# Gate units of a merge computed inside the attention stage before it

### What is the reference?

```python
proj = h @ w_in                      # among it q_m and gate_logits (3 x 1024)
...
sc_m = jnp.einsum('bqhd,bmhd->bhqm', q_m, k_m).astype(jnp.float32) * (M_HEAD_DIM ** -0.5)
p_m = jax.nn.softmax(sc_m, axis=-1).astype(v_m.dtype)
o_m = jnp.einsum('bhqm,bmhd->bqhd', p_m, v_m)
...
branch = jnp.einsum('nbsw,nwd->nbsd', ys, w_branch)
gates = jax.nn.sigmoid(gate_logits.reshape(b, s, N_BRANCH, D_MODEL))
merged = jnp.einsum('bsnd,nbsd->bsd', gates, branch)
x = x + merged @ w_out
```

### Which lines change?

Six gate units, (7, 0..3, 1), (1, 0, 2) and (1, 2, 2), are computed in the memory attention, each as two pieces of four matmuls, a piece between two steps. They are written to the two banks of pair 1, so that the scores have pair 0 alone, and step n's scores wait for the Exp of step n - 1. DVE copies each unit as float32 to memory of weights that are no longer used; ACT reads it there in the merge. The same memory later receives tiles of x, whose loads wait for that read. The weight block of the gates of dc 7, branch 1 is loaded first in the stage.

```diff
             def pe_scores(n):
-                if n >= 2:
-                    pe.wait_ge(at_p.s, b_p + n - 1)
-                pe_score_pass(steps[n], pairs[n % 2]).then_inc(at_s.s, 1)
+                if n >= score_pairs:
+                    pe.wait_ge(at_p.s, b_p + n - score_pairs + 1)
+                pe_score_pass(steps[n], pairs[n % score_pairs]).then_inc(at_s.s, 1)
...
-                        act.activation(out=pT[n % NP][:, :, lo:hi], in_=pairs[n % 2][:, :, lo:hi], func=AF.Exp, scale=float(scale)).then_inc(at_p.s, 1)
+                        act.activation(out=pT[n % NP][:, :, lo:hi], in_=pairs[n % score_pairs][:, :, lo:hi], func=AF.Exp, scale=float(scale)).then_inc(at_p.s, 1)
...
+        spare = [wb[k][:, 2 * a:2 * a + 2, 0:512].rearrange("p a n -> p (a n)").bitcast(F32) for k in range(2) for a in range(4)]
+        ahead = [(7, tc, 1) for tc in range(4)] + [(1, 0, 2), (1, 2, 2)]
+        ahead_in = [4, 5, 6, 7, 0, 1]
+
+        def gates_ahead(freed):
+            b0 = fl_mm.b
+
+            def pe_ahead():
+                for k, (dc, tc, n) in enumerate(ahead):
+                    bank = pairs[1][:, k % 2, :]
+                    for kc in range(8):
+                        if kc % 4 == 0:
+                            yield 0.85 + 0.1 * (2 * k + 1 + kc // 4)
+                        if kc == 0:
+                            if k == 0:
+                                pe.wait_ge(freed[0], freed[1])
+                            if k >= 2:
+                                pe.wait_ge(fl_out.s, b0 + k - 1)
+                            pe.wait_ge(fl_w.s, 3 if dc == 7 else 4)
+                        inst = pe.matmul(bank, lhsT=wg[1][:, n, kc, :], rhs=hT[:, kc, tc * 512:(tc + 1) * 512], start=(kc == 0), stop=(kc == 7), skip_group_check=True)
+                    inst.then_inc(fl_mm.s, 1)
+
+            def dve_ahead():
+                for k in range(len(ahead)):
+                    yield 0.85 + 0.1 * (2 * k + 3)
+                    dve.wait_ge(fl_mm.s, b0 + k + 1)
+                    dve.tensor_copy(out=spare[ahead_in[k]], in_=pairs[1][:, k % 2, :]).then_inc(fl_out.s, 1)
+
+            def leave():
+                fl_mm.b += len(ahead)
+
+            return {"pe": pe_ahead(), "dve": dve_ahead()}, leave
+
         def merge_begin():
 
             def pe_begin():
                 yield 4.0
                 pe.wait_ge(f_w.s, 1)
-                pe.wait_ge(at_p.s, at_p.b + 15)
+                pe.wait_ge(at_p.s, at_p.b + 16)
                 for tc in range(2):
                     pe_mm(banks[tc][:, 0:512], lambda kc: wg[0][:, 2, kc, :], lambda kc: hT[:, kc, tc * 512:(tc + 1) * 512], 8).then_inc(f_g.s, 1)
-                pe.wait_ge(at_p.s, at_p.b + 16)
+                pe.wait_ge(fl_out.s, fl_mm.b + len(ahead))
                 for n in range(2):
                     pe_mm(banks[2 + n][:, 0:512], lambda kw: wbn[0][:, n, kw, :], lambda kw: yT[n][:, kw, 0:512], 4).then_inc(f_b.s, 1)
 
             return {"pe": pe_begin()}, lambda: None
 
-        merge_blocks = []
+        merge_blocks = [(win_d[0:1024, C_G + 1920:C_G + 2048], 8, 128, wg[1][:, 1, :, :], GK_NORM, fl_w, None)]
         for dc in range(8):
-            own = [n for n in range(3) if dc >= (8, 7, 0)[n]]
+            own = [2]
             for n in own:
                 c0 = C_G + n * 1024 + dc * 128
-                merge_blocks.append((win_d[0:1024, c0:c0 + 128], 8, 128, wg[dc % 2][:, n, :, :], GK_NORM, None, (f_b, (dc - 1) * 12) if dc >= 2 and n == own[0] else None))
+                merge_blocks.append((win_d[0:1024, c0:c0 + 128], 8, 128, wg[dc % 2][:, n, :, :], GK_NORM, fl_w if dc == 1 else None, (f_b, (dc - 1) * 12) if dc >= 2 and n == own[0] else None))
             for n in range(3):
                 merge_blocks.append((wbr_d[n * 512:(n + 1) * 512, dc * 128:(dc + 1) * 128], 4, 128, wbn[dc % 2][:, n, :, :], None, f_w if n == 2 else None, None))
...
-                if c == 0 and h < 2:
-                    pe.wait_ge(lh_free.s, free0 + 7 + h)
+                if c == 0 and h == 0:
+                    pe.wait_ge(lh_free.s, free0 + 7)
...
-                    part(attention_stage(pt, [(c, h) for c in range(4) for h in range(4)], mem_scores, mem_values, lambda step: (0, 512), 128 ** -0.5, lambda step: None, yT[2]), 0.8, 2.8),
-                    part(load_stage([], merge_blocks[:8]), 0.9, 2.6), part(held_stage(), 0.9, 2.8), part(merge_begin(), None, None))
+                    part(attention_stage(pt, [(c, h) for c in range(4) for h in range(4)], mem_scores, mem_values, lambda step: (0, 512), 128 ** -0.5, lambda step: None, yT[2], score_pairs=1), 0.8, 2.8),
+                    part(gates_ahead((lh_free.s, free0 + 8)), None, None),
+                    part(load_stage([], merge_blocks[:9]), 0.9, 2.6), part(held_stage(), 0.9, 2.8), part(merge_begin(), None, None))
...
+            xres = ring(pf, "xres", [128, 512], F32, 5) + spare
...
+            kept = {units.index(u): a for u, a in zip(ahead, ahead_in)}
+            fresh = [m for m in own_gate if m not in raw and m not in kept]
+            kept_by = {5 + a: m for m, a in kept.items()}
...
+                        elif m in kept:
+                            src = spare[kept[m]]
...
+                    elif m in kept_by:
+                        sp.wait_ge(f_s.s, rank[kept_by[m]] + 1)
```

More of the change, by code:

```diff
@@ L971, in build_program, with attention_stage @@
         NP = 6
-        def attention_stage(st, steps, pe_score_pass, pe_value_pass, span_of, scale, mask_of, yTn, crossed=False, dve_inverse=lambda step: False, y_there=None, memory=None, begin_busy=0):
+        def attention_stage(st, steps, pe_score_pass, pe_value_pass, span_of, scale, mask_of, yTn, crossed=False, dve_inverse=lambda step: False, y_there=None, memory=None, begin_busy=0, score_pairs=2):
             if memory is None:
@@ L2181, in build_program @@
             macc = ring(pf, "macc", [128, 512], F32, 2)
-            xres = ring(pf, "xres", [128, 512], F32, 5) + [wb[k][:, 2 * a:2 * a + 2, 0:512].rearrange("p a n -> p (a n)").bitcast(F32) for k in range(2) for a in range(4)]
+            xres = ring(pf, "xres", [128, 512], F32, 5) + spare
             XR = len(xres)
@@ L2194, in build_program @@
             units = [(dc, tc, n) for dc in range(8) for tc in range(4) for n in range(3)]
-            merge_load, _ = load_stage([], merge_blocks[8:])
+            merge_load, _ = load_stage([], merge_blocks[9:])
             held = [m for m, (dc, tc, n) in enumerate(units) if n == 0]
@@ L2201, in build_program @@
             rank = {m: r for r, m in enumerate(own_gate)}
-            fresh = [m for m in own_gate if m not in raw]
+            kept = {units.index(u): a for u, a in zip(ahead, ahead_in)}
+            fresh = [m for m in own_gate if m not in raw and m not in kept]
+            kept_by = {5 + a: m for m, a in kept.items()}
             product = [banks[2 + m % 6][:, 0:512] for m in range(len(units))]
```

### Where does the old version spend its time?

The page is one execution under the profiler, slowest core; times in us unless marked ns, Lnnn a source line. Parts: engine busy times, 40 slices in busy tenths (PEclk is TensorE's granted clock), DMA queues, the critical chain, the costliest instruction groups (busy, mean ns, idle before and its releaser), DMA issues.

```text
span 1203.6 us, 23294 instructions; the slowest of 8 cores (1197.5 to 1203.6 us)
## 1 busy us (share of the span) xinstructions
PE 1077.0 (89%) x6664; PEld 489.4 (41%) x6664; DVE 871.8 (72%) x1305; ACT 870.5 (72%) x1383; POOL 353.9 (29%) x651
## 2 busy tenths in 40 slices
PE   2888889999999998888998888879999879999998
PEld 1553334444443443222265444433434423444443
DVE  4768888999999757777757757447865647878743
ACT  3759988999996669999955766699997695443300
POOL 3345444354445670000054547400000201223300
PEclk9999999999999999999999999999999999999999
DMA  8503331234556801000035831310000403776896
GB/s 226 166 16 89 89 79 29 58 83 132 153 146 166 146 18 36 2 5 2 1 70 139 235 106 63 114 71 1 1 1 1 141 1 98 209 210 185 243 298 210
DMA packets 158091, 121.56 MB, mean 101 GB/s; under 512 B 36496, under 2 KB 131856, under 8 KB 157712
## 3 DMA queue, kind: packets, MB, share of 16 engines
q1 hardware_dynamic: 141552, 90.18, 28.3%
q10 hardware_dynamic: 16416, 29.89, 7.3%
HBM read 87.34 MB, written 28.31 MB: 96 GB/s over the span
## 4 chain that ended last, share of the span: by engine, by line
PE 62%; ACT 13%; issue 10%; DVE 9%; DMA 2%; SPq 1%; POOL 1%; ACTq 1%; PEldq 1%; DVEq 0%; PEld 0%; POOLq 0%
PE bank L336 39%; PE bank L1113 8%; PE bank L1127 4%; ACT sb_keep L1039 3%; PE bank L1136 2%; PE bank L1305 2%; PE bank L1319 2%; ACT sb_pT L1039 1%; DVE sb_bhss L1821 1%; PE bank L1138 1%; ACT sb_keep L1341 1%; DVE sb_keep L1358 1%; PE bank L88 1%; DMA sb_keep<-x 1%; ACT sb_keep L1042 1%
## 5 line engine op out<-in xcount | busy, mean ns | idle before, releaser
L336 PE MATMUL bank<-sb_wb,sb_hT 128*128 128x512 bf16 (+3 forms) x1024 | 190.2, 341 | 10.4 <-POOLq L317 4.8
L1458 DVE TENSOR_SCALAR_CACHE_REDUCE sb_keep<-sb_irow,sb_bmid 128x384 bf16<-128x384 f32 (+2 forms) x144 | 169.8, 1246 | 1.8
L1039 ACT ACTIVATE sb_pT<-bank 128x1024 bf16<-128x1024 f32 (+1 forms) x160 | 148.8, 979 | 8.8 <-PE bank L1113 4.4
L1039 ACT ACTIVATE sb_keep<-bank 128x1024 bf16<-128x1024 f32 (+1 forms) x144 | 132.0, 1014 | 5.6 <-PE bank L1113 5.4
L336 PEld LDWEIGHTS bank<-sb_wb,sb_hT 128*128 128x128 bf16 x1024 | 91.5, 99 | 94.7 <-issue 16.2
L285 POOL TENSOR_TENSOR sb_wb<-sb_stg,sb_gk 128x1024 bf16<-128x1024 f32 (+1 forms) x42 | 79.1, 1886 | 155.5 <-PE bank L1138 117.2
L1050 DVE TENSOR_TENSOR sb_keep<-sb_keep,sb_maskT 128x1024 bf16<-128x1024 bf16 (+3 forms) x160 | 96.0, 627 | 36.4 <-ACT sb_keep L1039 36.4
L285 POOL TENSOR_TENSOR sb_wg<-sb_stg,sb_gk 128x1024 bf16<-128x1024 f32 x9 | 17.5, 1946 | 276.1 <-DMA sb_stg<-w_in 169.6
L1113 PE MATMUL bank<-sb_qbT,sb_kbT 96*128 96x512 bf16 (+3 forms) x320 | 83.9, 345 | 9.7 <-ACT sb_pT L1039 7.2
L336 PE MATMUL bank<-sb_yT,sb_wbn 128*128 128x512 bf16 x384 | 88.8, 379 | 0.4 <-PEq L80 0.4
L336 PE MATMUL bank<-sb_hT,sb_wb 128*128 128x512 bf16 x384 | 83.4, 379 | 0.0
(11 more groups left out here) (271 smaller groups left out, 2191.8 us busy)
## 6 DMA issues: line engine op xcount, KB each, us to landing
sb_stg<-w_in SPq DMA_DIRECT2D x57, 512.0 KB, 5.1
sb_keep<-x SPq DMA_DIRECT2D x16, 512.0 KB, 5.4
ga<-sb_maskT SPq DMA_DIRECT2D x32, 256.0 KB, 2.8
out<-sb_oo ACTq DMA_DIRECT2D x32, 256.0 KB, 5.4
sb_hg<-ga ACTq DMA_DIRECT2D x29, 256.0 KB, 3.6
sb_hr<-gb ACTq DMA_DIRECT2D x25, 256.0 KB, 4.0
sb_stg<-w_br SPq DMA_DIRECT2D x24, 256.0 KB, 3.9
sb_wb<-x SPq DMA_DIRECT2D x17, 256.0 KB, 6.4
```

The lines of the kernel that those rows point to most:

```text
L336: inst = pe.matmul(ps_ap, lhsT=lhs_of(kc), rhs=rhs_of(kc), start=(kc == 0), stop=(kc == kch - 1))
L1039: act.activation(out=pT[n % NP][:, :, lo:hi], in_=pairs[n % 2][:, :, lo:hi], func=AF.Exp, scale=float(scale)).then_inc(at_p.s, 1)
L1458: dve.tensor_scalar(out=jv[r][:, 0:(i + 1) * 128], in0=row(i), scalar1=mid[:, c:c + 1], scalar2=0.0, op0=ALU.is_ge, op1=ALU.add, accum_out ...
```

### What were the times without the change?

| | |
|---|---|
| median of 3 runs | 1205.07 us (1205.07 to 1208.34) |
| the profiled execution: its time, its span | 1204.79 us, 1203.6 us |
| PE / DVE / ACT / POOL busy | 89% / 72% / 72% / 29% |
| memory attention, about | 960 to 1002 us |
| merge and output, about | 1002 to 1203.6 us |
| granted clock, mean of each core | 0.993 to 0.996 |

### What happened to the run time?

The edit hardly moved the run time (+0.32%).

The changed kernel takes 1208.49 us (median of 16 runs, lowest 1206.38), the kernel before 1205.07 us in 16 runs beside it. The ratio is 1.0032, 95% interval 1.0020 to 1.0045: slower by about a third of a per cent, where 1201.4 us had been forecast.

A forecast was written before the change was run, and what follows sets the result against it. It took TensorE to bound the merge and a loop through PE, ACT and DVE to bound the memory attention. Terms: -10.4 + 4.0 + 2.7 = -3.7 us, giving 1201.4 us, between 1197.5 and 1205.5.

The forecast's parts named there:

- all of it comes off the end: Merge: PE is the limit and DVE has room, so the removed 48 gate matmuls' 10.4 us shorten it fully.
- 10.4 us of the merge's own time: Merge: 48 gate matmuls removed, sized from sixteen taking 3.62 us, save about 10.4 us.
- 4.0 us in the steady steps: Memory attention loop: pieces delay the next Exp; two steps take about 4.95 us, adding 4.0 us over ten steps.
- 2.7 us at the start: Attention start: first two pieces at clock 0.62, with the single score pair, delay the first value pass about 2.7 us.
- One pair of score banks alone costs little: Memory attention: a single score pair costs little, since ACT has a Ln and an Exp to do meanwhile.
- The feared way to a slower time: Attention: six copies delay DVE's multiply, half clock lasts two more pieces; 13 us growth, 1207.5 us; slower had chance 0.13.

### Why was the prediction wrong?

The forecast was 1201.4 us, from 10.4 us out of the merge, 4.0 into the steady steps of the attention and 2.7 into its start. The measured time is 1208.49 us, on the other side of the kernel before.

- **The step that failed: "all of it comes off the end".** The merge was bound by PE for all of its 145.6 us, and that was taken as enough; the row it was read from (1004 to 1175 us) also held 31 us of the output stage, where PE was without a gap too. But the work behind it was already waiting on transfers by a hair: the last of the eight blocks of output weights was ready only 0.9 to 5.5 us ahead of the merge's end. With the merge 8.5 us shorter, the output weights come last and PE waits 1.5 to 3.75 us for them. The load of those blocks queues behind the last channel block's own weights, whose buffers come free only as the merge proceeds. Four of the six units were taken from the channel block after that point, so the time between release and need shrinks by four units, 6.9 us at 0.216 us a matmul. From the issue of that block's gate weights to the end of the merge it was 52.7 us before and 46.7 after, in the mean of the cores; to the end of the last cast it stayed at 49.2 and 48.9 us, though one weight block of 512 KB had been moved out of that stretch. So the lead fell by 5.6 us, from 3.4 ahead to 2.2 late. Whether bandwidth or the ring of staging buffers sets the pace of these loads was not tested.
- **The main cause of the measured outcome is that DMA is full where the merge ends, so PE time saved ahead of it comes back as waiting.** The 23 us from the end of the merge on, core 1, first of the kernel before and then of the changed one (busy time by engine, then clock, DMA share, GB/s):

```profile
1144.00:1167.00 23.00, 23.00 (x109) 10.39 (x107) 10.17 (x15) 0.92 (x2) 0.00 (x0) 1.00 0.94 296
```
```profile
1137.00:1160.00 23.00, 20.31 (x95) 9.12 (x94) 10.57 (x16) 1.75 (x3) 1.04 (x1) 1.00 1.01 324
```

  DMA had little to spare before the change (a share of 0.84 to 0.99 in the 23 us behind the merge on the eight cores) and less after it (0.93 to 1.01). When the first half of the output projection waited for its own four weight blocks alone, the wait vanished, but in the profiled execution the output stage took 62.4 us, as much as wait and output together without that (62.5); PE then waited behind the stores of output tiles. Over the runs the mean of the cores fell by 2.1 us, to 0.8 below the kernel before, of the 3.0 that merge and attention would leave. With 19 loads of x (256 KB each) left out as well, the output stage took 58.7 us on average and the phases from the attention on were 3.9 us shorter, while the kernel before gained 0.4 us by the same cut; over the runs the mean of the cores was then 2.3 us below the kernel before with the same cut (1197.5 against 1199.8). In the profiled executions the balance is 8.5 us off the merge, 5.6 on the attention, 2.7 of new wait and 0.6 of longer output: 0.3 us longer, before rounding.
- **Why that is 0.3% of time and not 0.03%.** The metric is the slowest core. The four cores whose clock fell behind the new wait took 60.4 to 61.4 us for the output, the others 58.5 to 58.7. In 12 runs of the changed kernel the slowest core lay 5.1 us above the mean of the eight; in 30 runs of the kernel before, beside the experiments, 3.7 us. That is 1.4 of the 3.4 us. In the same runs the mean of the cores rose by 1.3 us (1200.3 to 1201.6), where the phases of the profiled executions show 0.3. These runs were not made beside each other; the difference of 1.0 us, and the last 0.7 of the 3.4, were not traced to a cause.
- **10.4 us of the merge's own time: mis-sized, 8.5 measured.** 48 matmuls left it, but PE, which had no waits there, now has six to nine short ones (cores 1, 3 and 6; most of them 0.26 us from the due start of a matmul to its start, the longest 0.47), 1.6 to 2.5 us in sum. Most come once in each channel block, behind an add of DVE that takes 1.4 to 2 us instead of 0.69 while POOL multiplies and casts gate weights. Core 1 of the changed kernel:

```profile
1049.17 1.90 POOL L285 TENSOR_TENSOR sb_wg<-sb_stg,sb_gk 128x1024 bf16<-128x1024 f32 x1 [8.45 <-PE bank L336]
1049.60 2.02 DVE L2308 TENSOR_TENSOR sb_macc<-sb_macc,sb_tmpf 128x512 f32<-128x512 f32 x1
1051.01 1.07 POOL L283 CAST sb_wbn<-sb_stg 128x512 bf16<-128x512 f32 x1
```

  The kernel before has such adds too (1.45, 1.58, 1.79 and 2.20 us). That they reach PE only now, since it runs closer to DVE, is read from the traces and was not tested. SBUF — State Buffer in the Trainium skill, section "SBUF: two separate sides", says that a DVE operation with two inputs in SBUF and a GpSimd operation that reads SBUF exclude each other for the whole instruction; the trace agrees: this add took 2.02 us against 0.69 and ended at 1051.62, 0.55 us behind the end of POOL's multiply.
- **4.0 us in the steady steps: right.** From the first value pass to the first gate matmul the time rose from 31.3 to 35.3 us, and two steps took the forecast 4.95 us. The reason held as well: with the same pieces moved ahead of the value pass, two steps took 4.31 us.
- **2.7 us at the start: too much, 1.6 measured, by a reason that held on part of the cores.** The first two pieces were to run at half clock. On cores 1, 2 and 6 the clock was 1.00 from the first scores on, ahead of any piece, and the first value pass came 7.6 us behind them; on the other five it was 0.56 to 0.85 in the first 4 us and 0.59 to 0.85 in the next 4, and the pass came after 8.05 to 8.6 us. In the kernel before it came after 6.4 us in the mean. With the change the clock was 1.00 on all eight cores from the 9th to the 12th us.
- **"One pair of score banks alone costs little": wrong in size.** Alone, with no gate moved, it makes the attention 3.4 us longer, 2.3 of them before the first value pass, and the kernel 0.29% slower. In the change the pieces hide part of that: between them, the pair and the pieces cost 1.6 us before the first value pass.
- **The feared way to a slower time** (copies of DVE delaying its multiply, 13 us more attention; by its own terms that gives 1207.7 us and not the 1207.5 stated) did not happen: the attention grew by 5.6 us, and two steps took 4.31 us with the same six copies once the pieces stood ahead of the value pass. That the time came out near that figure is chance. The kernel became slower by a way that was not named.

### What carries over to other kernels?

An engine that is busy without a gap bounds a stage only as long as nothing else is late: before taking work from it, read how long before the stage's end the last input of the next stage is ready, on every core. If that lead (here 0.9 to 5.5 us) is less than the gain, part of the gain comes back as a wait: here 2.7 of 8.5 us. Where DMA is at its full share behind the stage, splitting a wait moves some of it to a later wait; with fewer bytes there the waits were gone. Moving the bytes earlier was not tried. And work put into a loop through several engines costs by its place (4.95 us for two steps behind the value pass, 4.31 ahead of it): put it where its engine waits for another, not between a result and the operation that the next engine waits for.

### What did the runs show of the hardware?

- A wait of 2 to 4 us on PE can cost more than itself: with it in the stretch the granted clock was 0.66 in the mean of 10 us on core 6, and on the four cores whose clock fell the output stage was 2 to 3 us longer. It isn't a matter of length alone in these runs: core 1 waited 2.85 us and kept its clock, core 7 waited 2.15 us and lost it for a while (0.79 in a stretch of 8 us).
- With all eight cores running the same program, a core moved 283 to 324 GB/s over 23 us at a DMA share of 1.01 to 1.03 (two cores read, one of the changed kernel and one with the wait for the weights split), and 375 GB/s from 1141 to 1151 us on core 1 of the changed kernel. HBM Reference in the Trainium skill gives about 358 GB/s as a core's share; the measured means lie below it and that stretch slightly above.
- Small work can pay for part of itself through the clock. With one pair of score banks, core 0 had these 4 us, the 9th to the 12th behind its first scores, first without the pieces and then with them:

```profile
963.36:967.36 4.00, 3.96 (x10) 1.46 (x11) 0.00 (x0) 1.92 (x3) 0.00 (x0) 0.50 0.00 0
```
```profile
962.45:966.45 4.00, 3.86 (x19) 1.77 (x19) 0.69 (x1) 2.52 (x5) 0.00 (x0) 1.00 0.00 0
```

  Without them the clock was 0.50 to 0.59 in that stretch on all eight cores, with them 1.00 on all eight. In the stretch of 4 us before it PE had been busy for 1.32 to 1.39 us without the pieces and for 2.6 to 4.0 with them, and the first value pass came 8.7 us behind the first scores against 8.0. It isn't so wherever they stand: ahead of the value pass and with the wait for the weights split, it came after 9.1 us.
